# Output projection finished by token tile, bf16 digits in the dispatch, expert conversions moved ahead, and row gathers one by one

## What was changed

The chunks 2 and 3 of the output projection are computed alternately by token tile: tile t of chunk 3, then tile t + 2 of chunk 2. The norm, the transposes and the logits of a token tile follow two tiles behind, between the products. The reciprocal root, made once for 8 tiles before, is made for each tile. The logits go to other PSUM banks (6 and 7). The one-hot matrices of the dispatch and the digits of the rows that they carry (a token tile index and a row in it) are bf16, and VectorE puts the two digits together in four instructions instead of one. The conversions of the first three expert weight chunks are put ahead: on both engines in the router and dispatch. And of the first three row gathers each is issued when the one before has landed.

```diff
@@ -122,12 +122,14 @@
 
+WO_TAIL = [(2, 0), (2, 1)] + [x for t in range(TT) for x in ((3, t), (2, t + 2))[:2 if t + 2 < TT else 1]]
+_wo = lambda l: [(("wo", l, c, t), True) for c in range(2) for t in range(TT)] + [(("wo", l, c, t), True) for c, t in WO_TAIL]
 TILES = [(("mem", l, c, t), False) for l in range(2) for c in range(2) for t in range(MT)]
 TILES += [(("qm", 0, 0, t), False) for t in range(TT)]
-TILES += [(("wo", 0, c, t), True) for c in range(4) for t in range(TT)]
+TILES += _wo(0)
 TILES += [(("kv", 0, c, t), False) for c in (0, 2, 1, 3) for t in range(TT)]
 TILES += [(("qm", 1, 0, t), False) for t in range(TT)] + [(("qs", 1, c, t), False) for c in range(2) for t in range(TT)]
-TILES += [(("wo", 1, c, t), True) for c in range(4) for t in range(TT)]
+TILES += _wo(1)
 TILE = {k: n for n, (k, _) in enumerate(TILES)}
@@ -193,7 +195,7 @@
         desc = sb("desc", [P, NEXP])
-        rows = sb("rows", [P, 2, NPAIR])
+        rows = sb("rows", [P, 2, NPAIR], BF16)
         iota_i = junk[:].bitcast(I32)
@@ -232,10 +234,11 @@
                    [("sgm", [P, 2, 2, P], F32), ("actm", [P, 2, 2, P], F32), ("rt", [P, 1408], F32),
-                    ("rT", [P, 2, KT, P], F32), ("avi", [P, NPAIR, 2, NTILE], F32), ("aoh", [P, NPAIR, NTILE], F32)],
+                    ("rT", [P, 2, KT, P], F32), ("avi", [P, NPAIR, 2, NTILE], BF16), ("aoh", [P, NPAIR, NTILE], BF16),
+                    ("square", [P, D], BF16)],
                    [("pad_e", [P, 6080], F32), ("wraw2", [P, 2048], F32)])
         X, gr = C["X"], E["gr"]
-        E["boh"] = E["rT"][:].rearrange("p a k n -> p (a k) n")
+        E["boh"] = E["rT"][:, 0].rearrange("p k n -> p (k n)").bitcast(BF16).rearrange("p (q n) -> p q n", n=P)
         C["pb1"] = C["hb2"][:, 0:D].rearrange("p (o n) -> p o n", o=1)
@@ -499,9 +502,9 @@
             link(pool.tensor_copy(desc[:], iota_i[:, 0:NEXP]))
-            link(pool.iota(iota_i[:, 0:NPAIR], pattern=[[0, TOPK], [P, TT]], base=-NOROW, channel_multiplier=1))
+            link(pool.iota(iota_i[:, 0:NPAIR], pattern=[[0, TOPK], [1, TT]], base=-NOROW // (TOPK * P), channel_multiplier=0))
             link(pool.tensor_copy(rows[:, 0, :], iota_i[:, 0:NPAIR]))
-            link(pool.iota(iota_i[:, 0:NPAIR], pattern=[[1, TOPK], [TOPK * P, TT]], base=-NOROW, channel_multiplier=TOPK))
+            link(pool.iota(iota_i[:, 0:NPAIR], pattern=[[1, TOPK], [0, TT]], base=0, channel_multiplier=TOPK))
             pool.tensor_copy(rows[:, 1, :], iota_i[:, 0:NPAIR]).then_inc(sem("consts"), 1)
@@ -521,6 +524,8 @@
                 for i in range(XGB):
+                    if i:
+                        pool.wait_ge(sem(f"xg_in{i - 1}"), 16 * (l * times(i - 1, XGB) + 1))
                     gather_x(i)
@@ -655,10 +660,20 @@
                 act.wait_ge(sem("lg_ready"), l * TT + 4 * h + 4)
-                act.activation(logits_half(h), PS[0:20, 2 + h, :], ACT.Copy).then_inc(sem("lg_out"), 1)
+                act.activation(logits_half(h), PS[0:20, 6 + h, :], ACT.Copy).then_inc(sem("lg_out"), 1)
 
             def router_and_dispatch(l):
-                for t in range(TT):
+                for n in range(TT + 2):
+                    if n < TT:
+                        m = SQ_BASE[f"ffn{l}"] + n
+                        tile_out(act, ("wo", l, 3, n))
+                        act.wait_ge(sem("sq_ready"), m)
+                        act.activation(E["square"][:], X[:, n, :], ACT.Square, accum_out=ssqx[:, n:n + 1]).then_inc(sem("sq_ready"), 1)
+                    if n < 2:
+                        continue
+                    if n == TT:
+                        advance(CH["in", l, 0], 0)
+                    t = n - 2
                     act.wait_ge(h_ready, NT_BASE[f"ffn{l}"] + t + 1)
@@ -670,9 +685,9 @@
                 logits_out(l, 1)
+                advance(CH["in", l, 0], 2)
                 act.wait_ge(sem("dg_ready"), l + 1)
                 act.activation(rt(*DG), rt(*DG), ACT.Exp).then_inc(sem("eg_ready"), 1)
-                advance(CH["in", l, 0], 0)
                 act.wait_ge(sem("dm_ready"), l + 1)
@@ -806,7 +821,6 @@
             def ffn(l):
-                stats(f"ffn{l}", lambda t: X[:, t, :], TT, lambda t: tile_out(act, ("wo", l, 3, t)))
                 router_and_dispatch(l)
@@ -1059,6 +1073,7 @@
 
+                advance(CH["in", l, 0], 1)
                 dve.wait_ge(sem("cnwready"), l + 1)
@@ -1097,9 +1112,14 @@
                 dve.tensor_scalar(grp[:, 0:NOVER], slots[:, 0:NOVER], float(NEXP - 1), None, ALU.min).then_inc(sem("grp_ready"), 1)
+                advance(CH["in", l, 0], 2)
                 dve.wait_ge(sem("slots_ready"), l + 1)
-                dve.tensor_scalar(idx[:].rearrange("p w i -> p (w i)"), PS[:, 4, 0:2 * NTILE], float(NOROW), None, ALU.add
-                                  ).then_inc(sem("idx_ready"), 1)
+                pair = rt(288, 288 + NTILE)
+                link(dve.tensor_copy(pair, PS[:, 4, NTILE:2 * NTILE]))
+                link(dve.scalar_tensor_tensor(out=pair, in0=PS[:, 4, 0:NTILE], scalar=float(TOPK * P), in1=pair, op0=ALU.mult,
+                                              op1=ALU.add))
+                link(dve.tensor_scalar(idx[:, 1, :], pair, float(NOROW), None, ALU.add))
+                dve.tensor_single_scalar(idx[:, 0, :], idx[:, 1, :], 1, ALU.arith_shift_right).then_inc(sem("idx_ready"), 1)
 
@@ -1150,16 +1169,40 @@
 
-            def residual(l):
-                for c in range(4):
+            def residual_and_norm(l):
+
+                def add(c, t):
+                    key = ("wo", l, c, t)
+                    dve.wait_ge(pj_ready, TILE[key] + 1)
+                    if c == 0:
+                        dve.wait_ge(sem(f"x_in{t}"), 32 + 16 * l)
+                    xs = X[:, t, c * WC:(c + 1) * WC]
+                    dve.tensor_tensor(xs, xs, PS[:, 2 + TILE[key] % 4, 0:WC], ALU.add).then_inc(pj_v, 1)
+
+                def token_norm(t):
+                    name = f"ffn{l}"
+                    dve.wait_ge(sem("sq_ready"), SQ_BASE[name] + t + 1)
+                    rsqrt(rsx[:, t:t + 1], ssqx[:, t:t + 1], 1, D)
+                    if t == 0:
+                        dve.wait_ge(sem("gain_in"), 16 * GB[name])
+                        dve.wait_ge(xp_ready, JOB[HB_BEFORE[name]] + 1)
+                    if t >= 2:
+                        dve.wait_ge(xp_ready, JOB[name, t - 2, 1] + 1)
+                        dve.wait_ge(sem(f"hn_stored{t % 2}"), 16 * (l * (TT // 2) + t // 2))
+                    dve.scalar_tensor_tensor(out=hb[:, (t % 2) * D:(t % 2) * D + D], in0=X[:, t, :], scalar=rsx[:, t:t + 1],
+                                             in1=gb[:], op0=ALU.mult, op1=ALU.mult).then_inc(h_ready, 1)
+
+                for c in range(2):
                     advance(CH["wo", l, c])
                     for t in range(TT):
-                        key = ("wo", l, c, t)
-                        dve.wait_ge(pj_ready, TILE[key] + 1)
-                        if c == 0:
-                            dve.wait_ge(sem(f"x_in{t}"), 32 + 16 * l)
-                        xs = X[:, t, c * WC:(c + 1) * WC]
-                        dve.tensor_tensor(xs, xs, PS[:, 2 + TILE[key] % 4, 0:WC], ALU.add).then_inc(pj_v, 1)
+                        add(c, t)
+                advance(CH["wo", l, 2])
+                for c, t in WO_TAIL:
+                    add(c, t)
+                    if c == 3 and t >= 1:
+                        token_norm(t - 1)
+                token_norm(TT - 1)
+                advance(CH["in", l, 0], 0)
 
@@ -1260,10 +1303,9 @@
                                       ALU.subtract).then_inc(sem("ln_lo"), 1)
-            residual(0)
+            residual_and_norm(0)
 
             def ffn(l):
-                norm(f"ffn{l}", lambda t: X[:, t, :], TT, lo=False)
                 dispatch(l)
@@ -1317,7 +1359,7 @@
             head_lo(SH - 1)
-            residual(1)
+            residual_and_norm(1)
             ffn(1)
@@ -1332,29 +1374,32 @@
 
-            def norm_jobs(name, tiles, after=None):
+            def norm_jobs(name, tiles):
                 for t in range(tiles):
                     pe.wait_ge(h_ready, NT_BASE[name] + t + 1)
-                    for h in range(2):
-                        b = job((name, t, h))
-                        for k in range(4):
-                            at_ = (t % 2) * D + 4 * h + k
-                            ins = pe.transpose(PS[:, b, k * P:(k + 1) * P], hb[:, at_:at_ + KT * (P - 1) + 1:KT], ident[:])
-                        ins.then_inc(xp_ready, 1)
-                    if after:
-                        after(t)
+                    norm_job(name, t)
+
+            def norm_job(name, t):
+                for h in range(2):
+                    b = job((name, t, h))
+                    for k in range(4):
+                        at_ = (t % 2) * D + 4 * h + k
+                        ins = pe.transpose(PS[:, b, k * P:(k + 1) * P], hb[:, at_:at_ + KT * (P - 1) + 1:KT], ident[:])
```

(43 more changed lines are left out.)

## The program it belongs to

```python
x = x + jnp.concatenate([mixed.astype(x.dtype), mem_out.astype(x.dtype)], axis=-1) @ w_out
x = x + hier_moe(rms_norm(x, ffn_norm_g[l]), ...)

def hier_moe(h, rg_w, rg_b, re_w, re_b, w_in, w_down):
    group_logits = tf @ rg_w + rg_b
    group_prob = jax.nn.softmax(group_logits, axis=-1)
    g_idx = jnp.argmax(group_logits, axis=-1)
    exp_logits = jnp.einsum("td,gde->tge", tf, re_w) + re_b
    sel_logits = jnp.einsum("tge,tg->te", exp_logits, g_onehot)
    top_v, top_i = lax.top_k(sel_logits, EXPERT_TOP_K)
    top_w = jax.nn.softmax(top_v, axis=-1) * g_gate
    ...
    for g in range(N_GROUPS):
        hu = jnp.einsum("td,edf->tef", t, w_in[g])
        a, u = jnp.split(hu, 2, axis=-1)
        act = jax.nn.silu(a) * u * gate[:, g, :, None]
        y = y + jnp.einsum("teh,ehd->td", act, w_down[g])
```

## Baseline

| what | value |
|---|---|
| median of 3 executions | 1543.94 us (1543.12 to 1546.3) |
| profiled execution | 1539.61 us, span 1537.9 us |
| TensorE busy | 83% of the span |
| mean granted clock of TensorE | 0.909 of full speed |
| wo of layer 0, 402 to 495 us: PE busy | 92.15 of 93.00 us |
| norm and router of layer 0, 495 to 527 us: PE busy | 25.96 of 32.00 us |
| dispatch of layer 0, 527 to 554 us: PE busy, clock | 11.16 of 27.00 us, 0.52 |
| MoE of layer 0, 590 to 620 us: PE busy, DMA | 30.00 of 30.00 us, 397 GB/s |
| MoE of layer 0, 620 to 680 us: PE busy, DMA | 60.00 of 60.00 us, 378 GB/s |
| same stages of layer 1: last wo product, `idx` written | 1251.1 us, 1309.65 us |
| ScalarE in layer 1, 1323.66 us, in the chain of waits: two `whi` conversions | 3.70 us |
| the reciprocal root of all 8 tiles in the norm, 12 small instructions on VectorE, layer 0 | 496.94 to 499.37 us |
| transposes of the first gathered tile of layer 0 start | 558.61 us |

### One profiled run, no edit

The page is one execution under the profiler, slowest core; times in us unless marked ns, Lnnn a source line. Parts: engine busy times, 40 slices in busy tenths (PEclk is TensorE's granted clock), DMA queues, the critical chain, the costliest instruction groups (busy, mean ns, idle before and its releaser), DMA issues.

```text
span 1537.9 us, 20329 instructions
## 1 busy us (share of the span) xinstructions
PE 1277.1 (83%) x7753; PEld 1034.5 (67%) x7753; DVE 886.3 (58%) x1534; ACT 621.9 (40%) x1163; POOL 204.6 (13%) x148
## 2 busy tenths in 40 slices
PE   3798995998698749999249999879998986799990
PEld 3676774655598648888139999755555975688770
DVE  3659979987522457777572135333443234577775
ACT  4431121134602326666332323446764031466650
POOL 1000000000000015665000000000000000365530
PEclk9799998999899869999759999989999997799995
DMA  7311200000230339999651010000003231699978
GB/s 276 83 31 27 56 28 28 1 1 14 111 109 34 133 125 373 380 378 341 248 196 40 29 49 22 1 1 1 1 1 116 91 120 45 229 377 374 369 252 328
DMA packets 90617, 208.23 MB, mean 135 GB/s; under 512 B 24693, under 2 KB 56439, under 8 KB 80536
## 3 DMA queue, kind: packets, MB, share of 16 engines
q1 hardware_dynamic: 57312, 158.35, 28.3%
q0 software_dynamic: 17856, 33.59, 5.9%
q10 hardware_dynamic: 15352, 14.98, 2.8%
HBM read 189.04 MB, written 49.28 MB: 155 GB/s over the span
## 4 chain that ended last, share of the span: by engine, by line
PE 71%; DVE 9%; DMA 8%; ACT 6%; issue 5%; SPq 0%; ACTq 0%; POOL 0%; DVEq 0%; POOLq 0%
PE PS L1365 8%; PE PS L1366 8%; PE PS L1367 8%; PE PS L1517 6%; PE PS L1505 3%; PE PS L1506 3%; PE PS L1507 3%; PE PS L1576 3%; PE PS L1486 3%; DMA yg<-ybuf 3%; PE PS L1342 3%; PE PS L1598 2%; PE PS L1600 2%; PE PS L1599 2%; DMA ybuf<-ysb,idx 2%
## 5 line engine op out<-in xcount | busy, mean ns | idle before, releaser
L1365 PE MATMUL PS<-whi,hth_a 128*128 128x256 f32 x768 | 218.9, 285 | 18.2 <-DVE htl_a L1261 12.6
L509 POOL DMA_INDIRECT xg<-hn,idx x62 | 64.2, 1036 | 1232.8 <-DVE idx L1101 1108.2
L1366 PE MATMUL PS<-wlo,hth_a 128*128 128x256 f32 x768 | 217.4, 283 | 0.0
L1367 PE MATMUL PS<-whi,htl_a 128*128 128x256 f32 x768 | 216.8, 282 | 0.0
L560 ACT ACTIVATE whi<-wraw 128x2048 fp32r<-128x2048 f32 (+1 forms) x81 | 153.2, 1896 | 131.2 <-PE PS L1367 73.0
L910 DVE TENSOR_TENSOR wlo<-wraw,whi 128x2048 fp32r<-128x2048 f32 (+1 forms) x81 | 182.7, 2259 | 16.4 <-ACT whi L560 16.3
L1365 PEld LDWEIGHTS PS<-whi,hth_a 128*128 128x128 f32 x768 | 147.5, 192 | 20.4 <-DVE htl_a L1261 13.5
L1366 PEld LDWEIGHTS PS<-wlo,hth_a 128*128 128x128 f32 x768 | 147.6, 192 | 0.2 <-issue 0.2
L1367 PEld LDWEIGHTS PS<-whi,htl_a 128*128 128x128 f32 x768 | 147.3, 192 | 0.0
L1505 PE MATMUL PS<-whi,xth 128*128 128x256 f32 x496 | 145.6, 293 | 0.0
L516 POOL DMA_INDIRECT ybuf<-ysb,idx x62 | 134.4, 2167 | 63.6 <-DVE ysb L1123 46.3
(11 more groups left out here) (245 smaller groups left out, 2615.9 us busy)
## 6 DMA issues: line engine op xcount, KB each, us to landing
wraw<-in_moe_w_in SPq DMA_DIRECT2D x62, 1024.0 KB, 8.8
dn<-in_moe_w_down SPq DMA_DIRECT2D x32, 512.0 KB, 9.5
yg<-ybuf SPq DMA_DIRECT2D x16, 1024.0 KB, 11.7
hb<-in_moe_w_down SPq DMA_DIRECT2D x30, 512.0 KB, 10.4
X<-in_x SPq DMA_DIRECT2D x16, 512.0 KB, 10.3
hn<-hb ACTq DMA_DIRECT2D x16, 512.0 KB, 2.7
wraw<-in_w_in_a SPq DMA_DIRECT2D x12, 512.0 KB, 5.3
wraw<-in_w_mem_kv SPq DMA_DIRECT2D x4, 1024.0 KB, 8.7
```

The lines of the kernel that those rows point to most:

```text
L1365: pe.matmul(o, hi(k)[:, tok], whi(n)[:, ws], start=k == 0, stop=False)
L1366: pe.matmul(o, hi(k)[:, tok], wlo(n)[:, ws], start=False, stop=False)
L1367: ins = pe.matmul(o, lo(k)[:, tok], whi(n)[:, ws], start=False, stop=k == nk - 1)
```

## Measured

Run time went up by 0.63%.

The changed kernel takes 1553.56 us (median of 9 executions, 1545.96 to 1564.46), the kernel before 1543.94 us (9 executions, 1540.9 to 1547.55). The ratio is 1.0063 with a 95% interval of 1.0039 to 1.0086: it is slower by about 10 us, where 1525 was forecast. Its executions also lie further apart, 18.5 us from lowest to highest against 6.7. The profiled execution took 1552.14 us, its span is 1550.4 us.

A forecast was written before the change was run, and what follows sets the result against it. A chain through all engines was taken to bound projection tail and dispatch, TensorE the MoE stage. Gains of 4.5, 3, 2 and 0 us gave 9.5 a layer, 19 for both: 1525 us, from 1515 to 1534.

The forecast's parts named there:

- moves the end by as much: MoE expert stage: TensorE is busy without a break, so a later or earlier start shifts the kernel's end equally.
- The early conversions: Start of the experts: conversions taken out free ScalarE ahead of the first Silu, about 2 us in each layer.
- TensorE bounds the expert stage: MoE stage: TensorE was taken as busy without a break, 60.00 of 60.00 us in the table.
- The tail of the projection: Last addition to last logits: 12.9 us of TensorE work moves forward, 31 us becomes about 26.5, a gain of 4.5.
- The dispatch: Dispatch in each layer: bf16 products and VectorE's low part take about 4.3 us in place of 7.3, gaining 3.
- The gathers: Row gathers before the experts: second lands sooner but starts after the first, early loads start just ahead; counted as 0.
- The other side: Early loads slow serial gathers to 9.6 us each (8 lost per layer), norms stall products 2; near 1547; slower 0.03.
- the projection by token tile and the bf16 products: Projection tail and dispatch: gains of 4.5 and 3 us in each layer.

## Review

### Why the prediction was wrong

The forecast was 1525 us, 19 us faster; measured were 1553.56 us, 10 us slower.

**The main cause.** The change moved most tensors in SBUF by 64 bytes, as a table of row digits became bf16, and with that each of the fp32 products of 128x256 in the projections started about 0.120 us after the one before it and not 0.1167. In the kernel before, with only the addresses changed, the time rose from 1543.81 to 1552.56 us; in the changed kernel, with 64 unused bytes put back, it fell from 1553.56 to 1539.41 us. The first difference, 8.75 us, is the addresses alone; the second, 14 us, may hold a part of the wait for a store that is told below. The key, value and query projections, which the diff doesn't touch, took 166.0 to 166.9 us in three kernels with the addresses of before, and 169.9 to 170.8 in five with those of the change. The step of the forecast that failed is that it took untouched code as unchanged in speed: it had no term for this, and its sentence that a later or earlier start of the expert stage "moves the end by as much" rests on the same. Nothing in the rows of before could give the size, but the diff showed a tensor of another size ahead of all the large ones.

**The early conversions.** The forecast gave them 2 us in each layer, as they free ScalarE ahead of the first Silu. They do, if by 1.3: in layer 0 the hidden product of the second tile began 5.5 us after that of the first, and 6.8 before. But with the conversions put back late the kernel took 1542.45 us, 11.1 less. Where these 11 us lie is shown only in part. Between the two profiled executions, whose spans differ by 9.9 us, the way from the last addition to the first hidden product is 8.0 us shorter in layer 0 and 6.0 in layer 1. In each layer 2.2 of this is the conversion on VectorE, which no longer stands ahead of `idx`. In layer 0, 5.5 is a wait for a store that isn't there, and since it is missing too in the kernel with 64 unused bytes and early conversions, it isn't shown to come from the conversions. The expert stage is 4.0 us shorter in layer 1 and 2.8 longer in layer 0.

The other step that failed is that TensorE bounds the expert stage and so its length is fixed. It was busy 60.00 of 60.00 us in layer 0 of the kernel before, but in layer 1 58.80 of 60.00 at 374 GB/s with a DMA share of 1.00, with scatters of 13 to 14 us already in the chain: that stage sits on the limit of the DMA as well. With the early conversions the stage of layer 1 takes 175.7 to 179.6 us, in four kernels, and waits for the scatter of results stand in its chain four or five times; without them it takes 171.3 to 175.6, in four others (the kernel before, that with only the addresses changed, and two with the conversions put back), with one or two such waits. In layer 0 there is no such order: 168.5 to 175.1 us with them, 169.2 to 172.7 without, and the 175.1, with four such waits, is the kernel whose first three gathers were issued at once. What brings a stage into the waits for the scatter, and why the rate in the middle of layer 1's is 351 GB/s in place of 374 long after the lead is used up, is not shown.

**The tail of the projection.** The terms were right: 12.9 us of transposes and logits moved ahead of the last product, and 13 to 14 us behind it. Where nothing disturbed it, the last addition to the end of the logits took 12.9 us. What was left out is a load: at the last product 2 MB of expert weights are asked for, and the store of token tile 5, asked for in the same microsecond, took 8.3 us beside them, where the median of the eight stores is 2.9. The norm of tile 7 waits for it. That made 18.4 us of 13, in both layers of the profiled execution. TensorE, idle for over 3 us, did the logits of the last two tiles in 5.53 us in place of 3.61, at a granted clock of 0.60 between 520 and 528 us (0.5 is the level of 1.2 GHz, 1 that of 2.4). With the loads held back until all stores had landed the kernel took 1544.93 us, 8.6 less, and the two tiles of logits 3.61 us at 0.97. The Trainium skill has a rule for it (page "DMA: Bandwidth & Descriptors", section "Queues, rings and completion order"): each DMA engine takes the queue rows that have work in turns, packet by packet. By that rule a store on ScalarE's queue beside three loads on SyncE's gets a part of the engines, and 8.3 us against 2.9 agrees with it in direction; why it is almost three times as long no run shows.

**The dispatch.** Forecast were 4.3 us in place of 7.3 from the one-hot matrices to `idx`, and it took 4.1 (548.11 to 552.25 us). The 16 products in bf16 took about 1 us and not 2, but VectorE set the end, as the forecast said, with the conversion in that gap.

**The gathers.** Counted as 0, they cost about 1.5 us in layer 0: from `idx` to the second gather's landing it took 13.6 us in place of 12.1. With the first three issued at once again, the way from the digit products to the first hidden product was 1.3 us shorter in each layer.

**The other side.** The forecast named as the strongest way to a slower kernel that early loads slow the gathers to 9.6 us each, with 1547 us. Its direction was right for the first gather (7.68 us in the chain), but the second took 4.16, and the large losses lay elsewhere: the loads slowed the stores, the scatters stood in the way of layer 1's expert stage, and the products slowed by themselves.

**What was left of the gain.** With the addresses of before and the conversions put back late the kernel takes 1528.77 us, 14 less than before, with the serial gathers still in it and, in layer 1 of the profiled execution, the wait for the store. The forecast had put 15 us on the projection by token tile and the bf16 products. So they are worth about what was forecast, and three side effects ate it: the addresses, the early conversions, and the loads beside the stores. Taken away alone they gave 14, 11 and 9 us, but these three can't be added. In the profiled executions with the addresses put back, with the conversions put back and with both, layer 0 had no wait for the store (12.9 us from the last addition to the logits), while layer 1 had it (17.1, 15.6 and 17.5), so up to 5.5 us of the 14 and of the 11 may be the third effect.

### What to carry to other kernels

When a diff resizes a small tensor, list which large ones lie behind it, and keep their addresses in a comparison (a few unused bytes are enough) before a difference is put down to the new order of work; a stretch of untouched code with another distance between product starts gives it away. When work is moved ahead, ask which transfers it releases and what small transfer on the critical path runs beside them. A stage that looks bound by TensorE may sit on the limit of its transfers too, and then a lead at its start may not be kept.

### What the runs showed that was not expected

- The start of operands in SBUF, at 4-byte elements and multiples of 32 bytes in both placements, changed the distance of fp32 products (128x128 by 128x256, at full granted clock) from 0.1167 to 0.1200 us, and the time of 1,344 products by 3.9 us in the kernel before and 3.9 in the changed one (4.8 between the two kernels). Only two placements were tried, so which property of the address counts is open. In the expert stage of the kernel before two tiles of three follow each other in 5.53 us and the third in 5.58 (its down products start at 643.08, 648.61, 654.19 and 659.72 us); there are three weight buffers in turn, of which one lies behind the table and two ahead of it. In the changed kernel those at 699.67, 705.26 and 710.85 us follow each other in 5.59, but with the addresses put back tiles of 5.52 to 5.70 us stand side by side (those at 645.04, 650.56 and 656.26), so the expert stage shows the effect less cleanly than the projections.
- A store of 512 KB took 2.6 us at the least and 8.3 beside 2 MB of loads.
- The nine executions of the changed kernel spread over 18.5 us, nine of the kernel before over 6.7, and 23 of it on another chip over 11.3. With the expert loads held behind the stores ten executions of the changed kernel spread over 6.1. That fits a wait for the store that comes in some executions and not in others, but one execution of each kernel was traced, so it is not shown.
